# Where eight cache copies of a hybrid decoder step are issued: first tile's time, or the second group's end

## The chip, the cores and the metric

One core of one Trainium2 chip runs the whole program. The metric is the device time of one execution in microseconds, the median of several runs. The kernel before takes 3400.57 us (median of 3 runs, 3398.47 to 3403.49).

## What is computed

One layer of a decoder for 1024 new prompt rows and 8 sample rows (one new token each, with a cache of 1024 past rows). All data is float32. Cut to what matters here:

```python
# attention with two sorts of heads, then x = x + W_out[...]
q_a, k_a, v_a, q_b, k_b, v_b = project(x, pos, norm_g, w_in)
x = mix_out(x, o_a, o_b, g_a, g_b, w_out)
# PEER: 8 heads x 16 experts of 16384 for each row, chosen by two top-16 lists
q = (hc @ w_q).reshape(PEER_CHUNK, PEER_HEADS, 2, PEER_QDIM // 2)
act = gelu(einsum('cd,chkd->chk', hc, u[eid]))
out = einsum('chk,chkd->cd', gate * act, v[eid])
# the sample's cache goes out shifted by one row, with the new row at its end
dil_s.append(concatenate([cache_dil_kv[l], stack([k_b, v_b])], axis=1)[:, S:])
```

The last line is what the change is about: for each of the 8 sample sequences 1023 rows of 4 KB go unchanged from an input to an output in device memory. No engine but the DMA touches them, and nothing in the kernel reads the output.

## The kernel before, in words

**Tiles and groups.** The prompt is cut into 8 tiles of 128 rows, and the sample is a ninth. They go through attention and projections in five groups: (0), (1, 2), (3, 4), (5, 6), (7, sample). For a group the stages are, by their names in the code: `z` (input projection, PE), `s`, `sm`, `se`, `p`, `pe`, `v`, `vd`, `vo` (attention of one head), `n1`, `n2`, `n3`, `nt` (norm of the heads' output), `o` (output projection, in two halves), `ox`, `os`, `on`, `oh`, `ht` (residual, norm, transposes), and then `q`, `k` and the rankings `r0` to `r3`, which give the expert indices of one head for the group's tiles.

**Picks.** Each tile has 128 places (8 heads of 16 experts). For a place GpSimd issues an indirect gather of 128 rows of `u` (L1322), VectorE makes the dot products (L2190), and 18 places later a gather of the rows of `v` (L1327) is weighed into the result by PE (L1579, after ScalarE has set the diagonal, L1818) or by VectorE (L2228). A gather moves 512 KB. The rings hold 6 tiles of `u` and 7 of `v`. The first gather of a head waits for that head's indices (`r_idx`, written at L2072).

**Order.** Attention and ranking of the group ahead run beside the picks of the tiles before. The order on PE, ScalarE and VectorE is fixed before the program is built: class `Planner` runs a small model of the engines with times written in the code, and each engine executes the list that comes out. Its model has one DMA line: a gather takes 1.33, a weight load 2.6, and a cache copy 11.0. The copies enter it in `transfers_of` (L445) and in `send` (L648). A stage that is ready together with a pick goes first if it is due. The engines don't look at the clock: an engine whose next item waits for a gather executes nothing behind it.

**SyncE's queue.** SyncE goes through `PLAN_SP`, all stages and places sorted by their end in the model, and at each does what hangs on it: `load_weights` waits until the buffer's last user on PE is done, `store_z` waits for the data, `load_xT` of the next group waits for the last query product of the group before, `load_x` waits for the earlier store from its slot. `cache_copy` (L1103) waits for nothing, and neither does its place in the list: it is issued when SyncE comes to it. The copies hang on `s` of tile 0 (heads 0, 2, 4, 6), on `n1` and `oh` of tile 0, and on places 20 and 60. At the end SyncE waits for all of them together (L1298).

Of the kernel before, what the change touches and what calls it, by code (L numbers as in the profile page):

```python
# [75 lines left out]
def prompt_of(group):  # L76
    return tuple(t for t in group if t != SAMPLE)
# [129 lines left out]
def pick_u(p):  # L207

    if p < AHEAD:
        return ("f", p)  # L210
    if p < AHEAD + NS:
        return ("s", p - AHEAD)
    if p < NT * P + NS:
        return ("f", p - NS)
    return None


def pick_v(p):
    return pick_u(p - LAG) if p >= LAG else None
# [179 lines left out]
    return "q", g, 2 * part + 1  # L399


ENGINES = ("PE", "ACT", "DVE")
HOP = 0.15
PACE = 2.9
# [3 lines left out]
class Planner:  # L408
# [4 lines left out]
    def __init__(self):  # L413
        self.on_pe = {}
        self.order = {e: [] for e in ENGINES}
        self.free = dict.fromkeys(ENGINES, 0.0)
        self.parts = {e: [(n, i, time) for n, s in enumerate(BASE) for i, (on, time) in enumerate(times_of(s)) if on == e]
                      for e in ENGINES}
        self.inputs = [inputs_of(n) for n in range(len(BASE))]
        self.weights = [weights_of(n) for n in range(len(BASE))]  # L420
        self.frees = [m for x in self.weights for m in x]
        self.base = dict.fromkeys(ENGINES, 0)
        self.part_end, self.begins = {}, {}
        self.given = {}
        for n, s in enumerate(BASE):
# [4 lines left out]
            if s[0] == "sgd":  # L430
                self.given[SAMPLE, 0] = n
        self.picks = {e: self.pick_line(e) for e in ENGINES}
        self.pick = dict.fromkeys(ENGINES, 0)
        self.ends = {}
# [10 lines left out]
    def transfers_of(self, n):  # L445

        s = BASE[n]
        if s[0] == "ze" and s[1] in ("kb", "vb"):
            return 1.4 if s[1] == "vb" else 0.7
        if s[0] == "ht":  # L450
            return 1.4
        if s[0] in ("n1", "oh") and s[1] == 0:
            return 11.0
        if s[0] in ("smul", "spv"):
            return 0.9
        return 0.0
# [170 lines left out]
    def send(self):  # L627

        if self.sent == len(self.gathers):
            return False  # L630
        k, p = g = self.gathers[self.sent]
        ready = self.pool
        if k == "u":
            u = pick_u(p)
            need = (SAMPLE, 0) if u[0] == "s" else (u[1] // P, u[1] % P // TOPK)
            n = self.given[need]
            key = (n, len(times_of(BASE[n])) - 1)
            if key not in self.part_end:
                return False
            ready = max(ready, self.part_end[key] + (HOP if u[0] == "f" else 12.0))  # L640
        older = self.nth[g]
        if older is not None:
            done = self.ends.get(("dot" if k == "u" else "weigh", older[1]))
            if done is None:
                return False
            ready = max(ready, done + HOP)
        self.pool = ready + 1.15
        if k == "u" and p % 40 == 20 and p < 80:  # L648
            self.others.append((ready, 11.0))
        for job in sorted(j for j in self.others if j[0] <= ready):  # L650
            self.dma = max(self.dma, job[0]) + job[1]
            self.others.remove(job)
        self.dma = max(self.dma, ready + 1.3) + 1.33
        self.landed[g] = self.dma + 1.6
        self.sent += 1
        if k == "v":
            at = self.landed[g]
            pe, dve = max(self.free["PE"], at - 6.0) + self.load("PE", p), max(self.free["DVE"], at - 6.0) + self.load("DVE", p)
            self.on_pe[p] = pick_v(p)[0] == "s" or pe + 0.6 <= dve
        return True  # L660
# [123 lines left out]
def build(nc, x_all, xT_all, cache_swa, cache_dil, w_in, sinks, w_out, w_q, keys, peer_u, peer_v, ident, gain_cols,  # L784
          ffn_gain, final_gain, rope_cs, mask_b, mask_a, mask_sb, mask_sa, iota16, eye8, eye_tok, head_mask, h_rows,
          y_p, y_s, swa_p, dil_p, swa_s, dil_s):
    with ExitStack() as ctx:
# [269 lines left out]
        def _(sp):  # L1057
# [36 lines left out]
            def load_x(t):  # L1094

                need(sp, y_out[t % ROWS], 16 * (t // ROWS))
                sp.dma_start(accs[:, t % ROWS, :], x_all[t * P:(t + 1) * P, :]).then_inc(x_in[t % ROWS], 16)
# [5 lines left out]
            def cache_copy(r):  # L1103
                n = 1023 * D
                src = cache_dil[r:r + 1].rearrange("r s n -> r (s n)")[:, D:D + n]
                dst = dil_s[r:r + 1].rearrange("r s n -> r (s n)")[:, 0:n]
                sp.dma_start(dst.rearrange("r (a b) -> (r a) b", a=176),
                             src.rearrange("r (a b) -> (r a) b", a=176)).then_inc(cache_out, 16)
# [53 lines left out]
            def cache_rows(dst, r, k_or_v):  # L1162
                c = cache_dil[r:r + 1, :, k_or_v * 512:k_or_v * 512 + 512].rearrange("r s n -> (r s) n")
                return ((dst[:, 0, :], c[896:1024, :]), (dst[0:96, 1, :], c[512:896:4, :]),
                        (dst[96:128, 1, :], c[0:512:16, :]))
# [48 lines left out]
            def sample_values(r):  # L1214
                if r:
                    sp.wait_ge(s_pv, r)
                else:
                    sp.wait_ge(s_mul, NS)
                for dst, src in cache_rows(s_v, r, 1):
                    sp.dma_start(dst, src).then_inc(sv_in, 16)  # L1220
                sp.dma_start(s_vA, cache_swa[r:r + 1, :].rearrange("r (s n) -> (r s) n", n=256)[:, P:256])\
                  .then_inc(sv_in, 16)
# [19 lines left out]
            copies = list(range(NS))  # L1242

            for what, s in PLAN_SP:
                if what == "stage":
                    for b, i in next_load.get(s[:3], ()):
                        load_weights(b, i)
                    if s == BASE[AT["ke", LAST, 15]]:
                        sample_scores_out()
                    if s[0] == "sgd":  # L1250
                        sample_picks_out()
                    if s[0] == "ze":
                        store_z(s[1], s[2])
                        if s[1:3] == ("kva", 0):
                            sp.dma_start(keysT[:, :, :], keys).then_inc(keys_in, 16)
                    elif s[0] == "s" and s[1] == 0 and s[2] % 2 == 0:
                        if s[2] == 4:
                            load_x(0)
                        cache_copy(copies.pop(0))
                        if s[2] == 6:  # L1260
                            sp.dma_start(swa_s[:, 0:127 * 256].rearrange("r (a b) -> r a b", a=16),
                                         cache_swa[:, 256:].rearrange("r (a b) -> r a b", a=16)).then_inc(cache_out, 16)
                    elif s[0] in ("n1", "oh") and s[1] == 0:
                        cache_copy(copies.pop(0))
                    elif s[0] == "ox" and s[1] == SAMPLE:
                        store_x2()
                    elif s[0] == "oh" and s[1] == SAMPLE:
                        store_h()
                    elif s[0] == "n1" and 0 < s[1] < ROWS:
                        load_x(s[1])  # L1270
                    elif s[0] == "n3" and s[1] == SAMPLE:
                        load_sample_x()
                    elif s[0] == "sin":
                        sample_in()
                        sample_keys(0)
                        sample_masks()
                    elif s[0] == "smul" and s[2] == 1:
                        if s[1] + 1 < NS:
                            sample_keys(s[1] + 1)
                        else:  # L1280
                            sample_values(0)
                    elif s[0] == "spv" and s[1] + 1 < NS:
                        sample_values(s[1] + 1)
                    if s[0] == "o" and s[2] == 1 and s[1] == GROUPS[GROUP_OF[s[1]]][0] and 0 < GROUP_OF[s[1]] < LAST:
                        g = GROUP_OF[s[1]]
                        sp.wait_ge(q_mm, 16 * g)
                        for t in prompt_of(GROUPS[g + 1]):
                            load_xT(t)
                else:
                    if final_at(s - 3) is not None:  # L1290
                        store_y(final_at(s - 3))
                    if final_at(s - 6) is not None and final_at(s - 6) + ROWS < SAMPLE:
                        load_x(final_at(s - 6) + ROWS)
                    if final_at(s - 6) == NT - 2:
                        load_sample_acc()
                    if copies and s % 40 == 20:
                        cache_copy(copies.pop(0))
            sp.wait_ge(cache_out, 16 * (NS + 3))  # L1298
            sp.wait_ge(row_out, 16 * (NT + 1))
            for i in range(ROWS):  # L1300
# [1099 lines left out]
```

## Time and profile before

| | |
|---|---|
| median of 3 runs | 3400.57 us |
| the profiled execution: its time, its span | 3398.44 us, 3396.4 us |
| busy in the span: PE, VectorE, ScalarE, GpSimd | 73%, 77%, 18%, 69% |
| moved by DMA | 1267.29 MB, mean 373 GB/s |
| cache copies | 8 of 4092 KB |

No engine is busy all the time; the DMA row of the page comes nearest to it. The share there is the mean busy share of the 16 DMA engines, and GB/s tells whether they moved much in it. The span divides by the gathers: from 0 to 164 us there are none, from 164 to 558 those of tile 0 are issued, then there are none until 632, and from there on those of the other tiles.

### The profile page before, as it was taken

The numbers are of one execution on the slowest core, as the hardware profiler recorded it, in microseconds if no ns is written. First come the engines' busy times: TensorE is split into PE (matmuls) and PEld (weight loads), VectorE is DVE, ScalarE is ACT, GpSimd is POOL, SyncE is SP. The second block draws the span as 40 slices with busy tenths as digits, with TensorE's granted clock in tenths as the row PEclk, the third lists the DMA queues.
The fourth block names the chain that finished last, engine by engine and source line by source line (L and its number), as shares of the span: only waits on it lengthen the run. The fifth ranks groups of instructions, "written<-read, shape, count | busy, mean of one in ns | idle before, by whom it ended". The sixth has DMA issues, their size and how long they took to land.

```text
span 3396.4 us, 29908 instructions
## 1 busy us (share of the span) xinstructions
PE 2489.8 (73%) x7166; PEld 1264.7 (37%) x7166; DVE 2608.9 (77%) x6414; ACT 607.4 (18%) x1797; POOL 2334.1 (69%) x2076
## 2 busy tenths in 40 slices
PE   6768776888866788887676689977775644676665
PEld 4434333544434354444333344443331211333221
DVE  1278787788887888888878888898866688889754
ACT  2212221112222111122122111121220100111110
POOL 0056674367777677777777777777777776777775
PEclk8788877898986889989887799998887966888788
DMA  9899997699999999999999999999999999999998
GB/s 335 302 369 409 386 371 270 262 406 393 349 367 347 376 405 412 403 382 388 365 370 365 382 407 410 402 382 376 374 358 390 396 381 400 391 408 393 362 375 306
DMA packets 335748, 1267.29 MB, mean 373 GB/s; under 512 B 40896, under 2 KB 43800, under 8 KB 322112
## 3 DMA queue, kind: packets, MB, share of 16 engines
q0 software_dynamic: 298368, 1086.46, 83.2%
q1 hardware_dynamic: 37208, 178.94, 13.9%
q8 instruction: 59, 0.97, 0.1%
q14 instruction: 113, 0.93, 0.1%
HBM read 1256.48 MB, written 43.37 MB: 383 GB/s over the span
## 4 chain that ended last, share of the span: by engine, by line
POOL 26%; PE 20%; DMA 19%; DVE 17%; issue 11%; DVEq 5%; ACT 1%; SPq 0%; ACTq 0%; POOLq 0%
POOL u_ring L1322 13%; POOL v_ring L1327 12%; DMA v_ring<-in_peer_v,idx 12%; PE acc L1579 10%; DVE u_ring L2190 4%; DMA u_ring<-in_peer_u,idx 4%; DVE accs L2228 4%; PE pS L1372 2%; PE pA L1511 2%; PE pS L1488 2%; DVEq L2227 2%; DMA o_all<-in_cache_swa 1%; DMA wbuf<-zS_scr 1%; PE pS L1421 1%; DVE topi L2008 1%
## 5 line engine op out<-in xcount | busy, mean ns | idle before, releaser
L1579 PE MATMUL acc<-v_ring,diag 128*128 128x512 f32 x2524 | 1399.0, 696 | 578.1 <-DMA v_ring<-in_peer_v,idx 463.9
L1322 POOL DMA_INDIRECT u_ring<-in_peer_u,idx x1024 | 1162.0, 1135 | 704.2 <-issue 287.3
L2190 DVE CUSTOM_DVE_ANT_0 u_ring<-u_ring,hb 128x1024 f32<-128x1024 f32 x1024 | 1237.2, 1221 | 253.6 <-DMA u_ring<-in_peer_u,idx 251.9
L1327 POOL DMA_INDIRECT v_ring<-in_peer_v,idx x1024 | 1146.8, 1120 | 331.0 <-issue 283.4
L1579 PEld LDWEIGHTS acc<-v_ring,diag 128*128 128x128 f32 x2524 | 516.1, 219 | 1294.1 <-issue 1081.9
L2228 DVE SCALAR_TENSOR_TENSOR accs<-v_ring,wv,accs 128x1024 f32<-128x1024 f32 x393 | 504.9, 1285 | 78.5 <-DMA v_ring<-in_peer_v,idx 44.4
L1818 ACT ACTIVATE diag<-idn,wv 128x128 f32<-128x128 f32 x631 | 234.8, 396 | 903.8 <-PE acc L1579 813.7
L1372 PE MATMUL pS<-wbuf,T 128*128 128x512 f32 (+1 forms) x640 | 265.9, 563 | 14.8 <-DVE T L1903 14.8
L1511 PE MATMUL pA<-T,wbuf 128*128 128x256 f32 (+2 forms) x1280 | 257.4, 358 | 14.8 <-ACT VB L1629 4.6
L1511 PEld LDWEIGHTS pA<-T,wbuf 128*128 128x128 f32 x1280 | 221.9, 205 | 67.2 <-issue 36.1
L1372 PEld LDWEIGHTS pS<-wbuf,T 128*128 128x128 f32 x640 | 123.9, 198 | 133.6 <-issue 129.0
L1488 PE MATMUL pS<-wbuf,T 128*128 128x512 f32 (+1 forms) x288 | 139.5, 647 | 21.4 <-DVE accs L1986 14.9
L1421 PE MATMUL pS<-KTB,qT 64*128 64x512 f32 (+3 forms) x176 | 84.0, 591 | 20.6 <-ACT o_all L1629 20.2
L1809 ACT ACTIVATE gl<-gl 128x16 f32<-128x16 f32 (+1 forms) x65 | 14.0, 215 | 467.1 <-DVE gl L2208 467.1
L1464 PEld LDWEIGHTS pM<-VB,PT 128*128 128x128 f32 x560 | 80.2, 217 | 43.9 <-ACT PT L1629 26.1
L1464 PE MATMUL pM<-VB,PT 128*128 128x64 f32 x560 | 80.9, 298 | 19.2 <-ACT PT L1629 19.2
L1689 ACT ACTIVATE S<-S,anm 128x128 f32<-128x128 f32 (+7 forms) x64 | 49.5, 774 | 249.6 <-DVE anm L1962 249.5
L1488 PEld LDWEIGHTS pS<-wbuf,T 128*128 128x128 f32 (+1 forms) x288 | 56.2, 198 | 101.5 <-issue 101.5
L1447 PE MATMUL pT<-idn,S 128*128 128x128 f32 x280 | 50.2, 320 | 56.3 <-ACT aden L1691 56.2
L2190 DVE DVE_READ_ACCUMULATOR2_ANT dots<- 128x1 f32 x1024 | 84.0, 82 | 0.0
L1955 DVE CUSTOM_DVE_ANT_0 S<-pS,maskB 128x256 f32<-128x256 f32 (+6 forms) x56 | 46.2, 825 | 47.8 <-PE pM L1424 24.2
L1447 PEld LDWEIGHTS pT<-idn,S 128*128 128x128 f32 x280 | 39.7, 166 | 93.4 <-ACT aden L1691 75.6
(239 smaller groups left out, 1920.8 us busy)
## 6 DMA issues: line engine op xcount, KB each, us to landing
wbuf<-in_w_in SPq DMA_DIRECT2D x40, 1024.0 KB, 8.0
wbuf<-in_w_q SPq DMA_DIRECT2D x40, 1024.0 KB, 8.1
out_dil_s<-in_cache_dil SPq DMA_DIRECT2D x8, 4092.0 KB
wbuf<-in_w_out SPq DMA_DIRECT2D x20, 1024.0 KB, 8.1
u_ring<-in_peer_u,idx POOLq DMA_INDIRECT x1024, 7.7
v_ring<-in_peer_v,idx POOLq DMA_INDIRECT x1024, 7.7
wbuf<-in_w_in SPq DMA_DIRECT2D x10, 512.0 KB, 5.1
T<-in_xT_all SPq DMA_DIRECT2D x8, 512.0 KB, 9.4
```

The lines of the kernel that those rows point to most:

```text
L1322: pool.indirect_dma_start(u_ring[:, entry % RU, :], None, table, bass.IndirectOffsetOnAxis(rows, 0))\
L1327: pool.indirect_dma_start(v_ring[:, entry % RV, :], None, peer_v, bass.IndirectOffsetOnAxis(rows, 0))\
L1372: m = pe.matmul(pS[0:R, 512 * (i % 2):512 * (i % 2) + w], xT[t][:, 4 * half + k, :], wbuf[:, b, k * w:(k + 1) * w], start=(half == 0 and k ...
L1421: pe.matmul(pS[:, b0 * P:b1 * P], qT[rows, q, 4 + p, :], KTB[rows, p, b0 * P:b1 * P], start=True, stop=True)
L1447: pe.transpose(pT[:, k * P:(k + 1) * P], S[:, k * P:(k + 1) * P], idn[:, :])
L1464: pe.matmul(pM[:, 0:64], PT[:, k, :], VB[:, k, cols], start=(k == 0), stop=(k == blocks_of(t) - 1))
L1488: m = pe.matmul(pS[0:R, half * 512:(half + 1) * 512], hT[g][:, k, columns(t)], wbuf[:, b, k % 4 * 512:(k % 4 + 1) * 512], start=(k == 0), ...
L1511: m = pe.matmul(pA[:, 0:width_of(GROUPS[g])], wbuf[:, b, k * 256 + i % 2 * P:k * 256 + (i % 2 + 1) * P], hT[g][:, k, :], start=(k == 0), s ...
L1579: m = pe.matmul(acc[0:R, half * 512:(half + 1) * 512], w, v_ring[:, entry % RV, half * 512:(half + 1) * 512], start=first, stop=last, skip ...
L1818: act.activation(diag[:, i % 4, :], idn[:, :], ACT.Copy, scale=wv[:, section % 2, v[1] % TOPK:v[1] % TOPK + 1]).then_inc(d_set, 1)
L2190: dve.tensor_tensor_reduce(row, row, hb[:, t % ROWS, :], 1.0, 0.0, ALU.mult, ALU.add, dots[:, section % 2, j:j + 1]).then_inc(u_used, 1)
L2228: dve.scalar_tensor_tensor(accs[:, t % ROWS, :], v_ring[:, e % RV, :], wv[:, section % 2, j:j + 1], accs[:, t % ROWS, :], ALU.mult, ALU.ad ...
```

## The change

Two copies leave `n1` and `oh` of tile 0, and two leave places 20 and 60. Four are hung on `s` of tile 2, head 6, on `n1` of tile 2, and on the second half of `o` of tiles 1 and 2. The planner's model gets its 11.0 at the new stages, and no longer at the four old ones; since its model changes, it may write another order for all engines. Within one stage the copy now comes after whatever else SyncE does there.

```diff
+LATE_COPIES = (("s", 2, 6), ("n1", 2, 0), ("o", 1, 1), ("o", 2, 1))
@@ transfers_of
-        if s[0] in ("n1", "oh") and s[1] == 0:
+        if s[:3] in LATE_COPIES:
             return 11.0
@@ send
-        if k == "u" and p % 40 == 20 and p < 80:
-            self.others.append((ready, 11.0))
@@ block.sync
-                    elif s[0] in ("n1", "oh") and s[1] == 0:
-                        cache_copy(copies.pop(0))
@@
+                    if s[:3] in LATE_COPIES:
+                        cache_copy(copies.pop(0))
                     if s[0] == "o" and s[2] == 1 and s[1] == GROUPS[GROUP_OF[s[1]]][0] and 0 < GROUP_OF[s[1]] < LAST:
                         g = GROUP_OF[s[1]]
                         sp.wait_ge(q_mm, 16 * g)
@@
-                    if copies and s % 40 == 20:
-                        cache_copy(copies.pop(0))
```

## Rows read from the trace of the kernel before

**Rows 1.** The page, part 2: 40 slices of 85 us, DMA share and GB/s.
```profile
DMA  9899997699999999999999999999999999999998
GB/s 335 302 369 409 386 371 270 262 406 393 349 367 347 376 405 412 403 382 388 365 370 365 382 407 410 402 382 376 374 358 390 396 381 400 391 408 393 362 375 306
```
**Rows 2.** Stretches: length, busy (x instructions) by engine, PE clock, DMA share, GB/s.
```profile
core 0: us, PE busy (x) PEld busy (x) DVE busy (x) ACT busy (x) POOL busy (x), PEclk, DMA share, GB/s
...
212.50:240.00 27.50, 14.02 (x36) 7.09 (x37) 12.72 (x36) 3.59 (x12) 11.05 (x11) 0.72 1.01 390
240.00:359.50 119.50, 102.75 (x349) 56.18 (x347) 103.24 (x312) 24.51 (x78) 80.62 (x72) 0.89 1.02 402
359.50:400.00 40.50, 25.89 (x78) 13.52 (x78) 28.80 (x96) 10.15 (x39) 19.57 (x20) 0.79 1.01 381
400.00:440.00 40.00, 25.76 (x65) 12.84 (x64) 32.34 (x70) 11.02 (x37) 30.62 (x30) 0.74 1.03 409
440.00:560.00 120.00, 79.53 (x246) 43.44 (x246) 100.65 (x199) 31.65 (x104) 93.95 (x82) 0.77 0.98 366
560.00:632.00 72.00, 58.66 (x209) 39.82 (x208) 37.19 (x130) 10.09 (x22) 0.00 (x0) 0.86 0.32 112
632.00:3396.00 2764.00, 2037.07 (x5672) 998.10 (x5670) 2219.77 (x5262) 476.56 (x1383) 2068.50 (x1834) 0.86 0.99 382
```
**Rows 3.** SyncE's timeline of issues, 50 to 612 us: start, length, instruction.
```profile
56.46 1.15 SPq L1107 DMA_DIRECT2D out_dil_s<-in_cache_dil  x2
...
124.21 0.52 SPq L1107 DMA_DIRECT2D out_dil_s<-in_cache_dil  x1
...
212.83 0.52 SPq L1107 DMA_DIRECT2D out_dil_s<-in_cache_dil  x1
...
359.57 0.52 SPq L1107 DMA_DIRECT2D out_dil_s<-in_cache_dil  x1
360.53 1.13 SPq L1097 DMA_DIRECT2D accs<-in_x_all  x2
361.71 1.10 SPq L1092 DMA_DIRECT2D T<-in_xT_all  x2
578.12 0.80 SPq L1074 DMA_DIRECT2D wbuf<-in_w_in  x2
584.99 22.43 SPq L1079 DMA_DIRECT2D wbuf<-in_w_q  x3
```
**Rows 4.** SyncE's waits up to 700 us: line, releaser, us in total, times, longest.
```profile
SPq L1074 <- PE pS L1488: 272.7, 2, 215.3
```
**Rows 5.** The chain that ended last, 0 to 700 us: start, length, piece.
```profile
123.36 10.78 DMA wbuf<-in_w_q
...
209.03 28.16 DMA u_ring<-in_peer_u,idx
...
360.56 23.95 DMA v_ring<-in_peer_v,idx
...
569.29 15.67 PE pS L1488 x32
```
**Rows 6.** Timeline of ScalarE at the first tile's transposes.
```profile
132.11 1.08 ACT L1629 ACTIVATE T<-pT 128x512 f32<-128x512 f32 x2 [6.26 <-PE pT L1498]
```
**Rows 7.** GpSimd alone in 20 us stretches: length, busy (x instructions), PE clock, share, GB/s.
```profile
220.00:240.00 20.00, 5.08 (x6) 0.76 1.01 377
...
400.00:420.00 20.00, 15.43 (x15) 0.73 1.03 409
```
**Rows 8.** Timeline of GpSimd round the stretch without gathers.
```profile
557.66 0.98 POOL L1327 DMA_INDIRECT v_ring<-in_peer_v,idx  x1 [0.30 <-issue]
632.20 0.94 POOL L1322 DMA_INDIRECT u_ring<-in_peer_u,idx  x1 [73.57 <-DVE idx L2072]
```
**Rows 9.** Timeline of VectorE at the end of tile 0's picks.
```profile
546.45 1.28 DVE L2228 SCALAR_TENSOR_TENSOR accs<-v_ring,wv,accs 128x1024 f32<-128x1024 f32 x1
...
567.82 1.21 DVE L1986 TENSOR_TENSOR accs<-accs,pS 128x1024 f32<-128x1024 f32 x1
```
**Rows 10.** Timeline of PE after the second group's output.
```profile
595.76 5.88 PE L1511 MATMUL pA<-T,wbuf 128*128 128x256 f32 x16 [1.22 <-issue]
```
**Rows 11.** The page, part 6: issues, KB each, median us to landing.
```profile
wbuf<-in_w_q SPq DMA_DIRECT2D x40, 1024.0 KB, 8.1
out_dil_s<-in_cache_dil SPq DMA_DIRECT2D x8, 4092.0 KB
```

## The prediction

> **What bounds the kernel now.** I read the page's two DMA rows first [rows 1]. From the third slice on nearly every slice has a share of 9 tenths, with two exceptions, slices 7 and 8 (510 to 680 us) with 270 and 262 GB/s. Then I cut the span at the gathers [rows 2]. From 212 to 560 us the DMA engines are busy at a share of 0.98 to 1.03, and where nothing else limits them they move 402 to 409 GB/s; I take 409 as what they can do. From 560 to 632 us the share is 0.32 at 112 GB/s, and from 632 to the end it is 0.99. The hole is no lack of DMA: GpSimd issues the last gather of tile 0 at 557.66 and the next at 632.20, after 73.57 us of waiting for VectorE's indices of tile 1 [rows 8]. So the DMA line carries the kernel, but the moment at which its second part can begin is set by a chain of stages: attention of tiles 1 and 2, output, queries, first ranking. I call that moment R, 632.2 now. Behind R the DMA has the same work in both kernels, because all eight copies are issued before R in both (below). So the change of the time is the change of R, and what a new order does behind it.
>
> **Where the copies go.** The diff names stages, but SyncE does not wait for stages, only for semaphores. SyncE's rows decide this [rows 3]: at 360.53 it issues the two loads of `x` that hang on `n1` of tiles 1 and 2, and at 361.71 the two of `xT` that hang on the second half of `o` of tile 1. VectorE is at tile 1's residual, which follows that `o`, only at 567.82 [rows 9]. Right after, SyncE stands for 215.3 us in the wait of the input weights for PE's L1488, the output projection [rows 4], and comes out at 578.12. Three of the four new places (`s` of tile 2 head 6, `n1` of tile 2, `o` of tile 1) lie in that list before this wait, the fourth behind it and behind the `w_q` load of its own stage. So three copies will be issued together at about 360 us, and only the fourth at about 586 us, in the hole. The count by stretches:
> - before the gathers: 6 copies before, 4 after;
> - in tile 0's gathers: 2 before (212.83 and 359.57), 3 after, all at 360;
> - in the hole: 0 before, 1 after.
>
> **The price of a copy.** 4092 KB are 4.19 MB, at 409 GB/s 10.2 us [rows 2, 11]. Beside gathers: in 220 to 240 us GpSimd issues 6 where it issues 15 at 400 to 420 [rows 7]; 9 missing, at 20 / 15 = 1.33 us each, are 12 us. VectorE is busy 12.72 of 27.5 us from 212.5 on, against 103.24 of 119.5 (86%) in the stretch behind it, so it lost 0.86 x 27.5 - 12.72 = 10.9 us of work [rows 2]. One `u` gather took 28.16 us to land there and one `v` gather 23.95 us after 360.56 [rows 5]. A copy in the gathers thus costs 10 to 12 us; I take 10.5.
>
> **The sum for R, part by part.**
> - Copies at `n1` and `oh` of tile 0 removed. They run where PE, VectorE and ScalarE do tile 0 from data on chip. What waits is the first `w_q` load, which lands at 134.14 (123.36 + 10.78) [rows 5], while ScalarE has the transposed input ready at about 133.2 [rows 6]. Gain 1.0 us; bounds 0 and 2.7, since 10.78 is 2.7 over the median landing of 8.1 [rows 11]. Next is late what was late anyway, ScalarE and PE.
> - The copy at 212.83 removed: -10.5. Bounds 0 (ranking on VectorE may fill the time and hold the picks as before) and -14.8 (all the idle time of VectorE, 27.5 - 12.72).
> - At 360 two copies more: 2 x 10.5 = +21.0. Bounds: VectorE lost 0.86 x 40.5 - 28.8 = 6.0 us there for one copy and 3 MB of loads, twice that is 12; by the missing gathers 24. I take the bytes' price, since two copies more meet a line that is already full for the 40 us behind (409 GB/s). The loads of `x` and `xT` behind the copies are needed only from 567 us on: no cost.
> - The fourth copy at 586: the DMA has room (0.32). The `w_q` load just before it lands by 595.8 even if it takes the 10.78 us of the same pair at 123.36, and PE starts on it at 595.76 [rows 3, 10]. +0.5, bounds 0 and +2.7.
> - The order. The planner's model drops 2 x 11.0 us of DMA time from tile 0's gathers until tile 2's head 6, so its gathers land earlier, and its list sets more picks ahead of each stage of tile 1's and 2's attention. The real gathers are late instead of early: the copies are still there, three at once. A stage behind a pick waits for that pick, so the chain to R is held longer than the gathers alone are. The first 11.0 (place 20) are answered by a real gain at 212.83; the second (place 60) are not. Nothing in the trace shows this cost, so it has bounds only: 0 (stages sit where they did) and +21 (two copies at the 10.5 above). I take +8: the unanswered 11.0, less some 3 us, as VectorE has 120 - 100.65 = 19.4 us of idle time in 440 to 560 [rows 2] and may win part back. The new stages' 11.0 come at head 6 and later, too late to undo it.
>
> Sum: -1.0 - 10.5 + 21.0 + 0.5 + 8 = +18.0 us. On the profiled execution that is 3398.4 + 18.0 = 3416.4 us. The median of the runs lies 2.1 above that execution, so I say 3418. With the bounds of the two large uncertain terms (order 0 to 21, relief at 212.83 between 0 and 14.8) the forecast's own case reaches from about 3406 to 3434.
>
> By the Trainium skill ("DMA: Bandwidth & Descriptors", section "Queues, rings and completion order") each DMA engine takes turns between the queues that have work, a packet at a time. This speaks for a milder form: gathers would keep about half of the line for a longer time. The trace agrees roughly: 6 gathers of 0.52 MB are 3.1 of the 7.5 MB moved in 220 to 240 us [rows 7]. By it three copies would need twice the time of their bytes, about 61 us, up to 421, which is still in the full stretch; the sum stays.
>
> **Rivals.**
> 1. Bytes only. The order keeps stages and picks as they stand, and R moves by the net copy: +18 - 8 = +10, or 3410. For: VectorE and PE both have idle time between picks (86% and less). Against: the engines execute a fixed list, and the chain of [rows 5] shows single gathers on it.
> 2. Faster: the copies are drawn out. From 440 to 560 us the line moves 366 of 409 GB/s, 43 x 120 us = 5.2 MB, or 12.6 us of spare time [rows 2]. If the copies got so small a share that they lasted into that stretch, this would come off, and the relief at 212.83 with all of VectorE's idle time would stand: -1 - 14.8 + 21 - 12.6 = -7.4, and 3393. It decides when the gathers keep over about two thirds of the line beside a copy; 3.1 of 7.5 MB is 41%, and a landing of 24 to 28 us speaks against it.
> 3. The change does what it says: SyncE comes to the copies at 516 to 582 us. Then the stall after 359.57 goes as well: -1 - 10.5 - 10.5 = -22, and two copies fall on gathers that the new order allows for; with half of their price 10 comes back, 3389. The rows of 360.53 and 361.71 are almost proof against it.
> 4. The new order decides: another division of `v` picks between PE and VectorE moves the 2764 us behind R [rows 2]. A shift of 0.3% of it is 8 us either way, 3392 to 3409, with R as in rival 1 or less. Nothing in the trace tells its sign.
>
> **How the numbers follow.** A measurement of this kernel can tell about 0.2%, 6.8 us, from no change. Forecast 0.50 (nearly all slower by over 0.2%), rival 1 0.15 (0.11 slower, 0.04 same), rival 2 0.14 (0.09 faster, 0.05 same), rival 3 0.03 (faster), rival 4 0.18 (0.05 faster, 0.09 same, 0.04 slower). Faster 0.17, same 0.18 with nothing of the forecast's own case, slower 0.65. The range takes rival 1 and most of 2 and 4: 3392 to 3434.
>
> **What would show it.** In the profile after: SyncE issues three copies in a row near 350 to 362 us and one near 590 to 605; none at 124 and 212. VectorE has no idle stretch at 215 to 237, and one of 25 us or more within 360 to 430, with GpSimd at some 6 to 8 gathers in 20 us. The first gather of tile 1, now at 632.20, comes near 650; at 642 rival 1 is right, at 625 rival 2. Behind it the rest lasts 2764 us as before; a rest that differs by more than 8 us is rival 4. The prediction is wrong if R stays, which means that the chain to R never waited for gathers, or if a copy beside gathers turns out to cost far less than its bytes.

## The result, and the profile after

The changed kernel takes 3423.42 us (median of 11 runs, 3409.02 to 3432.78), the kernel before beside it 3398.47 (11 runs, 3385.88 to 3406.33). The ratio is 1.0066, 95% interval 1.0045 to 1.0086: by it slower by about 22 us (the two medians differ by 25). The page of the profiled execution, and its DMA rows, which answer to [rows 1]:

```profile
span 3417.6 us, 29917 instructions
...
DMA  9599997799999999999999999999999999999998
GB/s 356 210 380 395 364 358 285 274 395 398 347 356 347 368 406 407 398 394 388 376 358 358 376 411 411 407 383 382 360 366 389 395 379 400 404 399 397 365 375 317
```

The second slice has a new hole (share 5 tenths, 210 GB/s against 302 before): the kernel before has there the two copies that now have left the first tile. The hole in slices 7 and 8 is hardly fuller (285 and 274 instead of 270 and 262). SyncE's timeline of issues, which answers to [rows 3]:

```profile
348.11 0.43 SPq L1097 DMA_DIRECT2D accs<-in_x_all  x1
348.58 0.56 SPq L1107 DMA_DIRECT2D out_dil_s<-in_cache_dil  x1
349.19 0.59 SPq L1097 DMA_DIRECT2D accs<-in_x_all  x1
349.81 2.58 SPq L1107 DMA_DIRECT2D out_dil_s<-in_cache_dil  x2
352.45 1.14 SPq L1092 DMA_DIRECT2D T<-in_xT_all  x2
594.70 0.80 SPq L1074 DMA_DIRECT2D wbuf<-in_w_in  x2
601.57 0.80 SPq L1079 DMA_DIRECT2D wbuf<-in_w_q  x2
602.41 0.52 SPq L1107 DMA_DIRECT2D out_dil_s<-in_cache_dil  x1
```

Three copies start within 4 us from 348.58 on, behind them SyncE stands for 241.1 us in the wait that lasted 215.3 before, and one copy starts in the hole. The stretches of the changed kernel, with the columns of [rows 2]:

```profile
212.00:240.00 28.00, 23.42 (x60) 11.05 (x59) 23.51 (x57) 2.06 (x7) 18.98 (x18) 0.82 1.02 413
...
347.00:440.00 93.00, 46.67 (x133) 23.74 (x131) 49.94 (x139) 16.75 (x62) 41.01 (x39) 0.69 1.01 375
...
571.00:649.00 78.00, 67.36 (x236) 43.61 (x235) 42.65 (x133) 12.29 (x31) 0.59 (x1) 0.87 0.47 170
649.00:3417.60 2768.60, 2047.32 (x5665) 997.70 (x5663) 2219.56 (x5263) 475.88 (x1381) 2067.13 (x1834) 0.86 0.99 381
```

From 212 to 240 us VectorE is now busy 23.51 us, against 12.72 of 27.5 before: the relief came. From 347 to 440 it is busy 49.94 of 93 us (54%), while the DMA engines are full (1.01). GpSimd in 20 us stretches, as in [rows 7], then the two longest waits of the timelines of PE and VectorE in it, and the chain:

```profile
360.00:380.00 20.00, 5.80 (x7) 0.55 0.99 358
380.00:400.00 20.00, 1.87 (x2) 0.50 0.93 306
400.00:420.00 20.00, 10.77 (x11) 0.75 1.02 411
```
```profile
400.41 3.75 PE L1577 MATMUL acc<-v_ring,diag 128*128 128x512 f32 x4 [23.20 <-DMA v_ring<-in_peer_v,idx]
402.84 1.23 DVE L2188 CUSTOM_DVE_ANT_0 u_ring<-u_ring,hb 128x1024 f32<-128x1024 f32 x1 [17.75 <-DMA u_ring<-in_peer_u,idx]
```
```profile
357.91 48.42 DMA u_ring<-in_peer_u,idx
406.36 1.23 DVE u_ring L2188
...
408.12 0.94 POOL u_ring L1320
...
409.36 13.61 DMA v_ring<-in_peer_v,idx
```

One gather takes 48.42 us to land, and GpSimd issues 2 gathers between 380 and 400 us, against 8 in the kernel before. Its timeline at the ends of the stretches, which answers to [rows 8]:

```profile
157.75 1.08 POOL L1320 DMA_INDIRECT u_ring<-in_peer_u,idx  x1 [157.30 <-DVE idx L2070]
...
570.65 0.94 POOL L1325 DMA_INDIRECT v_ring<-in_peer_v,idx  x1 [0.30 <-issue]
649.46 0.94 POOL L1320 DMA_INDIRECT u_ring<-in_peer_u,idx  x1 [77.87 <-DVE idx L2070]
```

The first gather of tile 0 comes at 157.75, at 164.08 in the kernel before:

```profile
164.08 1.08 POOL L1322 DMA_INDIRECT u_ring<-in_peer_u,idx  x1 [163.62 <-DVE idx L2072]
```

This moment lies near 158 or near 163 us from execution to execution, also among kernels with the same copies before it (159.05 and 162.95 in c and f below; 162.55 in d, which has the order of the changed kernel and its 4 copies before this moment). So the 6.3 us are no effect of the change, but for about 1 us (below, `w_q`). I therefore count **G**, from the first gather of tile 0 to the first of tile 1: 632.20 - 164.08 = 468.1 before, 649.46 - 157.75 = 491.7 after, +23.6 us. The difference of the spans closes: -6.3 (start) + 23.6 (G) + 3.9 (behind, 2768.1 against 2764.2) = 21.2 = 3417.6 - 3396.4.

### The profile page after: what moved, and what is told of

Read it like the earlier page. It is cut to its first block, busy times and chain, and to the rows that moved or that the text cites. A ratio compares the mean times of both kernels' runs of the same rounds, so it can differ in the third digit from the quotient of the medians.

```text
span 3417.6 us, 29917 instructions
## 1 busy us (share of the span) xinstructions
PE 2504.1 (73%) x7170; PEld 1262.9 (37%) x7170; DVE 2606.4 (76%) x6413; ACT 607.7 (18%) x1798; POOL 2330.8 (68%) x2076
## 4 chain that ended last, share of the span: by engine, by line
POOL 30%; DMA 18%; PE 18%; DVE 16%; issue 12%; DVEq 4%; ACT 1%; SPq 0%; ACTq 0%; POOLq 0%
POOL u_ring L1320 15%; POOL v_ring L1325 15%; DMA v_ring<-in_peer_v,idx 10%; PE acc L1577 8%; DMA u_ring<-in_peer_u,idx 6%; DVE u_ring L2188 4%; DVE accs L2226 3%; PE pS L1486 2%; PE pA L1509 2%; DMA o_all<-in_cache_swa 2%; PE pS L1370 2%; DVEq L2225 1%; DMA wbuf<-zS_scr 1%; PE pS L1419 1%; PE pS L1550 0%
## 5 line engine op out<-in xcount | busy, mean ns | idle before, releaser
L1577 PE MATMUL acc<-v_ring,diag 128*128 128x512 f32 x2528 | 1414.0, 701 | 587.4 <-DMA v_ring<-in_peer_v,idx 467.7
L1320 POOL DMA_INDIRECT u_ring<-in_peer_u,idx x1024 | 1147.4, 1120 | 720.2 <-issue 286.4
L1325 POOL DMA_INDIRECT v_ring<-in_peer_v,idx x1024 | 1158.4, 1131 | 340.3 <-issue 287.3
```

The source lines that it names most:

```text
L1320: pool.indirect_dma_start(u_ring[:, entry % RU, :], None, table, bass.IndirectOffsetOnAxis(rows, 0))\
L1325: pool.indirect_dma_start(v_ring[:, entry % RV, :], None, peer_v, bass.IndirectOffsetOnAxis(rows, 0))\
L1577: m = pe.matmul(acc[0:R, half * 512:(half + 1) * 512], w, v_ring[:, entry % RV, half * 512:(half + 1) * 512], start=first, stop=last, skip ...
```

## The experiments

All kernels but the changed one are the kernel before with the edits shown. "Old order" and "new order" are the lists of the planner of before and of the changed kernel. G and the stretch of tile 0's gathers (first to last) come from GpSimd's timeline of each profiled execution; ratios are against the kernel before on the same chip. In the last two rows the planner was told of copies that are not there.

| run | order | copies before / beside tile 0's gathers / in the hole | gathers' stretch | G | G less before | ratio (95%) |
|---|---|---|---|---|---|---|
| before | old | 6 / 2 / 0 | 393.6 | 468.1 | | 1 |
| after | new | 4 / 3 / 1 | 412.9 | 491.7 | +23.6 | 1.0066 (1.0045 to 1.0086) |
| a_old_order | old | 4 / 3 / 1 | 402.2 | 478.3 | +10.2 | 1.0045 (1.0028 to 1.0062) |
| b_old_places | new | 6 / 2 / 0 | 406.9 | 485.2 | +17.1 | 1.0053 (1.0028 to 1.0078) |
| c_two_in_hole | old | 6 / 0 / 2 | 375.0 | 454.7 | -13.4 | 0.9972 (0.9954 to 0.9991) |
| d_gated | new | 4 / 2 / 2 | 394.0 | 475.3 | +7.2 | 1.0018 (1.0000 to 1.0036) |
| e_two_at_60 | old | 6 / 2 / 0 | 389.1 | 465.4 | -2.7 | 0.9998 (0.9977 to 1.0020) |
| f_hole_after_q | old | 6 / 0 / 2 | 377.0 | 451.5 | -16.7 | 0.9957 (0.9937 to 0.9976) |
| g_hole_replanned | new | 6 / 0 / 2 | 382.2 | 461.1 | -7.0 | 0.9977 (0.9960 to 0.9995) |
| f2_hole_after_q (f again) | old | 6 / 0 / 2 | 376.0 | 451.0 | -17.1 | 0.9931 (0.9903 to 0.9959) |
| h_stages_ahead | stages earlier | 6 / 2 / 0 | 397.3 | 461.6 | -6.6 | 0.9988 (0.9969 to 1.0008) |
| i_one_phantom | stages earlier | 6 / 0 / 2 | 371.7 | 438.6 | -29.5 | 0.9919 (0.9890 to 0.9948) |

How far single executions can be read: f and f2 are the same kernel, and their G differ by 0.5 us, but what lies behind R, up to the end, by 14.6 (2781.6 and 2767.1). In all these executions that part lasts 2761.0 to 2785.1 us. So G is read from one execution, and what lies behind R is not; the ratios, which are of whole times, agree with G within their intervals. e lies 4.5 us under the kernel before in the gathers' stretch, where the two should be alike, so differences of a few us in G may also be chance.

**a_old_order: copies as changed, order as before.** Only the SyncE part of the change is made; the classes and methods of the planner stay.

> The order of the kernel before on all engines, but the copies issued as in the changed kernel: 4 before the gathers, 3 together near 350 to 360 us, 1 near 590. Theory (a net copy of 10.5 us in tile 0's gathers, and some 8 to 13 us because the new order sets more picks ahead of each attention stage): only the first is left, so the first gather of tile 1 comes about 10 us later than before (642) and the time is about 10 us longer (3408, ratio 1.003). Rival (the burst itself holds the fixed list, whatever the order): the whole loss of the changed kernel is here, 20 to 25 us (3420, ratio 1.0065).

G is +10.2, as the theory has it, though the full burst is there (three copies together, and a `u` gather of up to 48.9 us to landing in the view of `u_ring` from 340 to 480 us). GpSimd's timeline:

```profile
565.23 0.94 POOL L1326 DMA_INDIRECT v_ring<-in_peer_v,idx  x1 [0.30 <-issue]
641.41 0.94 POOL L1321 DMA_INDIRECT u_ring<-in_peer_u,idx  x1 [75.24 <-DVE idx L2071]
```

The ratio of 1.0045 is some 15 us (9.5 to 21), between the two expectations; the rival's 1.0065 lies outside the interval, and the theory's 1.003 just inside it (1.0028 is the end). The profiled execution lost 13 us behind R as well (2777.3 against 2764.2), which is within what f and f2 differ by.

**b_old_places: order as changed, copies as before.** Only the planner part is made (`transfers_of` and `send`).

> The changed kernel's order on all engines, but the copies issued where they were: 6 before the gathers, one near 210 and one near 360. Theory: the order allows for no copy beside tile 0's gathers, so the chain to tile 1's indices waits behind more picks: 8 to 13 us slower than before (ratio 1.003). Rival (the order is harmless): no change, 3398, ratio 1.000. Second rival (the new order moves the part behind the first gather of tile 1): the rest from there on differs from 2764 us by more than 5.

```profile
570.42 0.94 POOL L1327 DMA_INDIRECT v_ring<-in_peer_v,idx  x1 [0.30 <-issue]
648.71 0.94 POOL L1322 DMA_INDIRECT u_ring<-in_peer_u,idx  x1 [77.34 <-DVE idx L2072]
```

G is +17.1 and the ratio 1.0053 (some 18 us), with not one copy moved: more than the 8 to 13 us of the theory. The order alone costs about as much as the moved copies: more by G (17.1 against 10.2), the same by the ratios within their intervals. The two don't add up to the changed kernel's +23.6, so each costs less where the other is there too. The second rival's condition was met in the profiled execution, whose part behind R took 2785.1 us; but this was the slowest of the 12 executions (3435.74 us, their median 3418.05), and the ratio leaves no such loss beside the +17.1.

**c_two_in_hole and f_hole_after_q: the two copies beside the gathers go to the hole.** Old order, the other six copies untouched. The first issues one copy ahead of the `w_q` loads, the second both behind them. The planner still has its entries for places 20 and 60. The lines are those of f.

```diff
# c: stages ("o", 2, 0) and ("o", 2, 1), one copy each; f: both at ("o", 2, 1)
+                    if s[:3] == HOLE:
+                        cache_copy(copies.pop(0))
+                        cache_copy(copies.pop(0))
...
-                    if copies and s % 40 == 20:
-                        cache_copy(copies.pop(0))
```

> The kernel before with its order, the first six copies where they were, and the two that went out beside tile 0's gathers (near 213 and 360 us) issued at 578 and 585 us, in the stretch without gathers. Theory: each copy beside gathers costs about 10.5 us of the time to the first gather of tile 1, so this gains up to 21 us; since the order sets stages as if the copies were there, some of it may not come: first gather of tile 1 at 612 to 622, time 3378 to 3388, ratio 0.994 to 0.997. Rival (the chain to R is held by its own latency and the copies were hidden): 3398. Second rival (copies ahead of the query weights in SyncE's queue hold PE): R later by 5 to 15, 3403 to 3413.

> The kernel before with its order; the two copies of places 20 and 60 go out in the stretch without gathers, both behind the two loads of w_q instead of one ahead of them. In the run with one ahead, PE waited 4.88 us for w_q. Theory: that wait goes, so the first gather of tile 1 comes 18 us earlier than in the kernel before (counted from the first gather of tile 0), ratio 0.994 to 0.996. Rival (the next loads of SyncE then wait behind two copies): R as with one ahead, ratio 0.997.

In c the first gather of tile 1 comes at 613.75 us and the time is 3385.03, both as the theory had them. SyncE and PE in c:

```profile
556.58 0.54 SPq L1108 DMA_DIRECT2D out_dil_s<-in_cache_dil  x1
562.60 0.82 SPq L1080 DMA_DIRECT2D wbuf<-in_w_q  x2
563.47 0.52 SPq L1108 DMA_DIRECT2D out_dil_s<-in_cache_dil  x1
```
```profile
577.04 6.15 PE L1512 MATMUL pA<-T,wbuf 128*128 128x256 f32 x16 [4.88 <-DMA wbuf<-in_w_q]
```

SyncE and GpSimd in f:

```profile
567.25 0.81 SPq L1080 DMA_DIRECT2D wbuf<-in_w_q  x2
568.10 1.17 SPq L1108 DMA_DIRECT2D out_dil_s<-in_cache_dil  x2
```
```profile
539.92 0.97 POOL L1329 DMA_INDIRECT v_ring<-in_peer_v,idx  x1 [0.30 <-issue]
614.40 0.94 POOL L1324 DMA_INDIRECT u_ring<-in_peer_u,idx  x1 [73.51 <-DVE idx L2074]
```

In f the gathers' stretch is 16.6 us shorter than before and the wait for tile 1's indices is as long as before (73.51 against 73.57), with 2 copies in it. That gives a price for a copy beside gathers, (393.6 - 377.0) / 2 = 8.3 us; a_old_order with one copy more gives 402.2 - 393.6 = 8.6, c (393.6 - 375.0) / 2 = 9.3, and e, below, (389.1 - 377.0) / 2 = 6.1. In the new order it comes out at (406.9 - 382.2) / 2 = 12.4 us from b and g, and at (394.0 - 382.2) / 2 = 5.9 from d and g, where the second copy starts only 8 us ahead of the last gather. In the hole a copy cost nothing that these rows show, unless `w_q` stands behind it: in c PE waits 4.88 us there, in f 1.22, and c's G is 3.3 us longer. Both kernels are faster than the kernel before; f was run again:

> The version with both copies behind the loads of w_q in the stretch without gathers, again, beside the next one. Ratio 0.9957 as before, within its interval of 0.9937 to 0.9976.

The second time G is 451.0, and the ratio 0.9931 (0.9903 to 0.9959). 0.9931 lies just outside the first interval, where I had expected it inside; both intervals hold 0.9937 to 0.9959. So f beats the kernel before by some 14 to 21 us (the two ratios give 15 and 24), and the changed kernel by more.

**g_hole_replanned: f with the planner told of it.** The entry of places 20 and 60 is dropped, 22.0 is added at `o` of tile 2.

```diff
+        if s[:3] == HOLE:
+            return 22.0
...
-        if k == "u" and p % 40 == 20 and p < 80:
-            self.others.append((ready, 11.0))
```

> The same copies as in the run before it, but the planner is told so: no copy at places 20 and 60, 22.0 at the second half of tile 2's output. Its list then has 59 instead of 52 picks on VectorE ahead of tile 1's first softmax and 162 instead of 157 ahead of tile 2's last, as in the changed kernel. Theory (more picks ahead of each stage hold the chain to R, also when the list fits the copies): R 9 to 13 us later than with the old order, ratio near 0.998. Rival (the order cost only because it did not fit the copies): as with the old order or better, ratio 0.995 or less.

```profile
546.14 0.94 POOL L1329 DMA_INDIRECT v_ring<-in_peer_v,idx  x1 [0.30 <-issue]
625.08 0.93 POOL L1324 DMA_INDIRECT u_ring<-in_peer_u,idx  x1 [78.01 <-DVE idx L2074]
```

G is 9.7 us longer than in f, with the same copies, and the time 10.7 us (3393.04 against 3382.35). The list fits the copies here, and still it costs.

**d_gated: the change as its words have it.** SyncE waits until the stage has run before it issues the copy.

```diff
                     if s[:3] in LATE_COPIES:
+                        if s[0] == "s":
+                            sp.wait_ge(a_s, 8 * s[1] + s[2] + 1)
+                        elif s[0] == "n1":
+                            sp.wait_ge(a_pv, 8 * s[1] + 8)
+                        else:
+                            sp.wait_ge(o_mm, 2 * OI[s[1]] + 2)
                         cache_copy(copies.pop(0))
```

> The changed kernel, but SyncE waits at each late copy until its stage has run (scores of tile 2 head 6, heads of tile 2, output of tiles 1 and 2), so that the copies begin near 515, 540, 560 and 585 us and not three together near 350. Theory: the loss was made by the burst; with the copies where the order expects them the first gather of tile 1 comes 10 to 20 us earlier than in the kernel before: time 3380 to 3390, ratio 0.994 to 0.997. Rival (a copy costs the same anywhere beside gathers, and the order allows for it nowhere): as before plus a copy, 3405 to 3410.

```profile
515.47 0.56 SPq L1107 DMA_DIRECT2D out_dil_s<-in_cache_dil  x1
...
548.07 23.53 SPq L1107 DMA_DIRECT2D out_dil_s<-in_cache_dil  x2
```
```profile
520.00:540.00 20.00, 4.68 (x14) 3.19 (x14) 6.03 (x9) 0.84 (x4) 11.15 (x12) 0.51 0.94 344
```

The expected gain didn't come: G is +7.2 and the time 3406.9, as the rival had it. The copies of 515 and 548 us still lie beside tile 0's gathers, whose last is issued at 556.56, and VectorE falls to 6.03 us of 20 behind the first, as it did at 212 to 240 us before. (The gates also hold what stands behind them in SyncE's queue: the second load of `x` goes out at 516.07, those of `xT` at 571.66; whether this costs anything was not tried.) So even a change that did what it says would have moved two copies from one place beside gathers to another, and paid for the order.

**e_two_at_60: the same copies in a burst.** Old order; the copy of place 20 waits for that of place 60.

> The kernel before with its order, and its copy of place 20 issued together with that of place 60: none near 213, two together near 350 us. Theory (a copy beside tile 0's gathers costs its bytes, 9 to 10 us, wherever it lies): the stretch of tile 0's gathers lasts 392 us as before and the time is that of before, ratio 1.000 within 0.002. Rival (a burst is worse than single copies, since the rings run dry and the fixed list stands): 5 to 10 us slower, ratio 1.002 to 1.003.

The ratio is 0.9998 (0.9977 to 1.0020) and G is 2.7 us shorter than before: two copies together cost no more than two apart, to within some 7 us.

**h_stages_ahead and i_one_phantom: the order bent the other way.** f, and the planner is told of copies beside the gathers that are not there: at places 20, 40, 60, 80, 100 in h, at 20, 60, 100 in i.

```diff
-        if k == "u" and p % 40 == 20 and p < 80:
+        if k == "u" and p in (20, 60, 100):
```

> The copies in the stretch without gathers, behind the loads of w_q, and the order bent the other way: the planner is told of a copy at places 20, 40, 60, 80 and 100, of which none is there. VectorE then has 138 instead of 157 picks ahead of tile 2's last softmax. Theory: the chain to R is no longer held by picks; R comes 10 to 20 us earlier than with the old order (the gathers of tile 0 end later, beside the chain), and the time is 3360 to 3375, ratio 0.990 to 0.994. Rival (the picks left over have to be done ahead of tile 1's anyway and hold the part behind R): R earlier, but the time no better than with the old order.

> The same copies, and the planner is told of a third copy at place 100 that is not there: 152 instead of 157 picks on VectorE ahead of tile 2's last softmax. Theory (each pick less ahead of the stages brings R forward, about 2.5 us for each pick on VectorE): R 5 to 12 us earlier than in the version beside it, ratio 0.993. Rival (the chain of these heads is at its own latency by now, as single heads took 11 to 13 us): no change within 3 us.

In h, G is 461.6 and the ratio 0.9988 (0.9969 to 1.0008): worse than f, against the theory. SyncE's place in the list had moved with the order, and its copies went out at 545.86, ahead of the last gather at 556.42; the run doesn't separate this from the order, so it is inconclusive. GpSimd in i:

```profile
529.62 0.93 POOL L1329 DMA_INDIRECT v_ring<-in_peer_v,idx  x1 [0.30 <-issue]
596.48 0.94 POOL L1324 DMA_INDIRECT u_ring<-in_peer_u,idx  x1 [65.93 <-DVE idx L2074]
```

G is 596.48 - 157.88 = 438.6, 12.4 us under f beside it, with 5 picks fewer ahead of tile 2's last softmax, which is 2.5 us a pick. The time has a ratio of 0.9919 (0.9890 to 0.9948), 3 us under f beside it (3376.09 against 3379.12), which these runs can't tell from none, nor from the 12.4 of G. In the profiled executions the lead of i shrinks, from 16.8 us at tile 0's store (686.28 against 703.07) to 2.9 at tile 7's (3359.49 against 3362.43). Part of that lead was its early start; whether the rest was given back to later tiles because of the order stays open, since two executions of f alone differ by as much behind R.

## Why the prediction was right, point by point

- **Which place SyncE issues from: right.** Three copies at 349 us, one at 602, none at 124 and 212. The first gather of tile 1 came at 649.46 for the 650 of the forecast; the 6.3 us of an early start hide in it, so G is the better measure. The -1.0 of `w_q` lies ahead of G, so the forecast for G is +19.0, and +23.6 was measured.
- **The stall: right in kind, deeper than told.** GpSimd issued 7, 2 and 11 gathers in the three stretches of 20 us from 360 on, where I had 6 to 8. VectorE was idle for 43.06 us of 93 (93 - 49.94), its longest single wait 17.75 us where I had a stretch of 25; measured as in the prediction it lost 0.86 x 93 - 49.94 = 30.0 us of work, 10 for each of the three copies, the loads of `x` and `xT` included.
- **`w_q` at the start: -1.0, right.** From the start of PE's transposes to its first query product 134.18 - 130.10 = 4.1 us before, 127.52 - 124.33 = 3.2 after: -0.9.
- **The copies beside gathers: price 10.5, measured 5.9 to 12.4.** I priced a copy as its bytes at 409 GB/s or dearer. In the old order it was cheaper, 6.1 to 9.3; f, which has no copy there, moves only 375 GB/s in its gathers' stretch, so some of a copy may find room beside them, which was not tried apart. The net of one copy more came as +10.2 in a_old_order, where the forecast's sum without its order term and without `w_q` has -10.5 + 21.0 + 0.5 = +11.0: 8.6 in the gathers' stretch, where I had 10.5, and 1.6 in the wait for tile 1's indices (76.2 against 74.5), where I had 0.5 for the fourth copy. The two errors nearly cancel.
- **The order: sign right, size too small.** I took +8 within 0 to 21. The runs give G 9.7 (g less f), 13.4 (after less a) and 17.1 (b less before). This is the term that carries the difference: in the changed kernel 13.4 - 8 = +5.4 from the order and 10.2 - 11.0 = -0.8 from the copies make the 4.6 between +19.0 and +23.6. That the total came so near is in part luck, since no row had shown this term and its size rested on a wrong reason.
- **The reason for the size of that term was wrong.** I counted the entry of place 20 as answered by the real gain there, and only the one of place 60 as open. The lists say otherwise. VectorE's list has this many picks ahead of the softmax of tile 1's head 0, of tile 2's head 0 and head 7: 52, 106, 157 in the old order; 59, 107, 162 in the new one; 59, 107, 162 also when only place 20's entry is dropped; 52, 105, 160 when only place 60's is. By these counts place 20's entry does all of it. And the cost is there without any copy beside gathers (g against f), so it doesn't come from a misfit between list and copies; what is shown is that the same work, in the list with 7, 1 and 5 picks more ahead of these three softmaxes, reaches tile 1's indices later. That the picks ahead are the cause, and not something else in the lists (those of PE and ScalarE differ too), is argued from i, where 5 picks fewer go with a G shorter by 12.4 us, and not shown; h, with 19 fewer, can't bear it out, since its copies went out elsewhere.
- **Behind R nothing changes: not contradicted.** 2768.1 against 2764.2 us, within the 8 I allowed; but f and f2 differ by 14.6, so the limit of 8 us was finer than one execution can tell. The better ground is that the ratio's 22 us leave nothing beside the +23.6 of G.
- **The range: its top was added up wrongly.** Order 21 and relief 0 together give 18.0 + 13 + 10.5 = +41.5 us, or 3442, and not 3434. The result lies under either.
- **Rival 1 (bytes only)** is what a_old_order isolates; it is about half of the loss. **Rival 2 (copies drawn out)** fell: the copies took the line at once. My reading that gathers keep about half of it was wrong, though the counts fit engines that take turns packet by packet: from 360 to 380 us the gathers got as many packets as SyncE's transfers, but only 0.91 of 7.16 MB, 13% (rows in the last section). The 3.1 of 7.5 MB that I counted in [rows 7] were gathers issued, not moved. **Rival 3** fell twice, since SyncE comes early, and since even in d_gated the gain isn't there: I had priced its two copies beside gathers at half, and its order at nothing. **Rival 4** has nothing for it behind R; the new order acts ahead of it.

## What to carry to other kernels

A DMA that is hung on a stage of a plan is issued when its queue comes to it, not when the stage runs: look for the queue's last real wait, and count the transfers between such waits. A hole in the DMA's use is worth filling only with transfers that now run beside the work that the DMA limits: moving two copies from there into the hole gave some 14 to 21 us (ratio 0.9957 and 0.9931), while the two copies that the change took from before the gathers had cost 0.9 us there. Where a planner writes fixed orders, test its new order apart from the moved work; here it cost 9.7 to 17.1 us with the same copies in the same places.

## What the runs showed of the hardware

SyncE's transfers and the gathers lie in two queues, q1 and q0. The queues of the changed kernel from 360 to 380 us (packets, MB, share of the 16 engines):

```profile
q1 hardware_dynamic: 247, 6.22, 84.6%
q0 software_dynamic: 246, 0.91, 14.4%
```

Each queue got as many packets through as the other, but a packet of q1, where the copies are, had 25 KB and one of the gathers 3.7 KB (6.22 / 247 and 0.91 / 246, in thousands of bytes). From 380 to 400 us it is 198 packets to 203, 5.40 to 0.73 MB, and beside the single copy of the kernel before, from 213 to 225 us, 396 to 387, 4.32 to 1.42 MB. So while copies were queued the gathers advanced little: a single gather of 512 KB took 48.42 us to land beside three copies and 28.16 beside one (before, near 212 us). The longest landing of a `u` gather between 340 and 480 us is 26.2 us with one copy (before), 37.1 with two (e) and 48.4 with three, some 11 us more for each copy; in f, with none, it is 13.1 us.

In the 93 us from 347 on the DMA engines moved 375 GB/s at a share of 1.01, under the 409 that they reach with gathers alone (400 to 440 us in the kernel before). PE's granted clock was 0.55 of full speed from 360 to 380 us and 0.50 (1.2 of 2.4 GHz) from 380 to 400, in which PE executed nothing; from 400 to 420 us, with 14.18 us of work, it was 0.75.
